# Latent norms: one folded pair of rows for u2, and the first norm's own pair put on between the value blocks

**Profiler page.** The page is one execution under the profiler, slowest core; times in us unless marked ns, Lnnn a source line. Parts: engine busy times, 40 slices in busy tenths (PEclk is TensorE's granted clock), DMA queues, the critical chain, the costliest instruction groups (busy, mean ns, idle before and its releaser), DMA issues.

```text
span 2049.0 us, 22920 instructions
## 1 busy us (share of the span) xinstructions
PE 1851.6 (90%) x8148; PEld 1195.8 (58%) x8148; DVE 1342.7 (66%) x2645; ACT 284.8 (14%) x660; POOL 960.1 (47%) x1028
## 2 busy tenths in 40 slices
PE   5978799989899969998999999995789899979996
PEld 2756744457544436997888888883554333324442
DVE  1121476689758868999989886668986513335677
ACT  0120010036400001111110010004650000000000
POOL 1020027567645522325536556677766646535540
PEclk8999899989999989999999999997999999989998
DMA  8995638888899997548998999998889989999995
GB/s 360 366 378 204 256 139 301 279 318 298 287 349 329 318 365 257 187 165 303 338 373 327 394 341 405 406 396 278 273 296 410 399 326 409 410 409 398 409 409 217
DMA packets 166676, 670.19 MB, mean 327 GB/s; under 512 B 19340, under 2 KB 19468, under 8 KB 160940
## 3 DMA queue, kind: packets, MB, share of 16 engines
q0 software_dynamic: 112480, 410.79, 54.4%
q1 hardware_dynamic: 50352, 245.91, 30.7%
q10 hardware_dynamic: 3744, 12.14, 1.6%
HBM read 659.27 MB, written 7.39 MB: 325 GB/s over the span
## 4 chain that ended last, share of the span: by engine, by line
DMA 25%; PE 23%; DVE 20%; issue 16%; POOL 15%; POOLq 0%; ACTq 0%; ACT 0%; DVEq 0%
PE psum L858 13%; POOL arena L523 13%; DMA arena<-in_expert_u_dram,arena 12%; DMA arena<-in_expert_v_dram,arena 9%; DVE arena L1341 4%; DVE psum L1585 3%; PE psum L907 2%; PE psum L659 2%; PE psum L823 2%; DVE arena L1531 2%; DMA arena<-in_w_ada_dram 2%; POOL arena L518 2%; DVE arena L1527 1%; DVE arena L1627 1%; PE psum L634 1%
## 5 line engine op out<-in xcount | busy, mean ns | idle before, releaser
L1341 DVE CUSTOM_DVE_ANT_0 arena<-arena 128x1024 f32<-128x1024 f32 x384 | 462.3, 1225 | 197.7 <-DMA arena<-in_expert_u_dram,arena 190.9
L523 POOL DMA_INDIRECT arena<-in_expert_u_dram,arena x384 | 471.1, 1227 | 168.6 <-issue 98.9
L1585 DVE SCALAR_TENSOR_TENSOR psum<-arena,psum 128x1024 f32<-128x1024 f32 x254 | 327.2, 1288 | 221.2 <-DMA arena<-in_expert_v_dram,arena 204.8
L523 POOL DMA_INDIRECT arena<-in_expert_v_dram,arena x384 | 390.0, 1016 | 169.7 <-issue 102.5
L795 PE MATMUL psum<-arena 128*128 128x256 f32 x2048 | 444.5, 380 | 5.9 <-DMA arena<-in_expert_uT_dram 5.9
L858 PE MATMUL psum<-arena 128*128 128x512 f32 x1024 | 445.4, 595 | 2.0 <-DMA arena<-in_expert_v_dram 2.0
L795 PEld LDWEIGHTS psum<-arena 128*128 128x128 f32 x2048 | 389.7, 191 | 59.5 <-issue 6.3
L858 PEld LDWEIGHTS psum<-arena 128*128 128x128 f32 x1024 | 193.7, 191 | 257.0 <-issue 255.6
L518 POOL COPY arena<-arena 128x4 uint32 (+1 forms) x192 | 60.6, 316 | 425.1 <-DVE psum L1585 180.6
L938 PE MATMUL psum<-arena 128*128 128x128 f32 x1280 | 152.4, 280 | 4.8 <-issue 3.1
L938 PEld LDWEIGHTS psum<-arena 128*128 128x128 f32 x1280 | 149.0, 196 | 7.0 <-issue 6.3
(11 more groups left out here) (175 smaller groups left out, 1472.7 us busy)
## 6 DMA issues: line engine op xcount, KB each, us to landing
arena<-in_expert_uT_dram SPq DMA_DIRECT2D x128, 512.0 KB
arena<-in_expert_v_dram SPq DMA_DIRECT2D x128, 512.0 KB
arena<-in_w_in_dram SPq DMA_DIRECT2D x16, 2048.0 KB, 11.4
arena<-in_w_ada_dram SPq DMA_DIRECT2D x12, 2048.0 KB, 8.8
arena<-in_w_query_dram SPq DMA_DIRECT2D x8, 2048.0 KB, 17.0
arena<-in_w_in_dram SPq DMA_DIRECT2D x16, 512.0 KB, 6.3
arena<-in_w_o_dram SPq DMA_DIRECT2D x4, 2048.0 KB
arena<-in_expert_u_dram,arena POOLq DMA_INDIRECT x384
```

The lines of the kernel that those rows point to most:

```text
L523: pool.indirect_dma_start(slots[b], None, table[0], bass.IndirectOffsetOnAxis(ap=NUM[side][:, b:b + 1], axis=0)).then_inc(land, 16)
L1341: dve.tensor_tensor_reduce(UR[b], UR[b], U2B[e], 1.0, 0.0, ALU.mult, ALU.add, DOT[:, b:b + 1]).then_inc(u_free, 1)
L1585: dve.scalar_tensor_tensor(ys, row, weight, ys, ALU.mult, ALU.add).then_inc(v_free, 1)
```

**Timings so far.**

| | us |
|---|---|
| median of 3 runs | 2054.41 (2049.19 to 2054.97) |
| the profiled execution, own time | 2050.8 |
| its span | 2049.0 |
| TensorE busy | 1851.6 (90%) |
| VectorE busy | 1342.7 (66%) |
| GpSimd busy | 960.1 (47%) |
| ScalarE busy | 284.8 (14%) |

**Task.**

```python
def layer_norm(x, g, b):
    mu = jnp.mean(x, axis=-1, keepdims=True)
    var = jnp.mean(jnp.square(x - mu), axis=-1, keepdims=True)
    return (x - mu) * lax.rsqrt(var + LN_EPS) * g + b

sh1, sc1, ga1, sh2, sc2, ga2 = jnp.split(mods, 6, axis=-1)
...
x = layer_norm(ALPHA * x + ga1 * (merged @ w_o), ln1_g, ln1_b)
u2 = x * (1 + sc2) + sh2
x = layer_norm(ALPHA * x + ga2 * peer(u2, w_query, sub_keys, expert_u, expert_v), ln2_g, ln2_b)
```

**Modification.** For tiles 1 to 4 the first norm stops after subtracting the mean and dividing by the deviation; this goes to `x1_d`. u2 is formed with one pair of rows, gain times scale and shift times scale plus the modulation's shift, made by `fold` in three operations after the first latent merge block. `lift` puts the first norm's gain and shift on the four reloaded tiles, after 96 of the 128 value rows of tile 2; it reads two more rows, broadcast over 128 partitions (512 KB each) by loads placed beside those of the last norm.

```diff
--- before.py
+++ after.py
@@ -217,6 +217,7 @@
         PRM2 = [[at(2048 + 1024 * i, D) for i in range(3)], [at(34816 + 1024 * i, D) for i in range(3)]]
         HOT_J, HOT_I = [[at(8192 + 1024 * (i + n), BATCH, NKEYS) for i in (0, 2)] for n in (0, 1)]
         COLUMNS = UT[:, :, 2 * P:3 * P]
+        LN1 = [UT[:, :, t * P:(t + 1) * P] for t in DENSE]
         DIGITS = {e: [at(2 * P * d, HK), at(2 * P * d + P, HK)] for d, e in enumerate(DENSE)}
 
         small = [47104]
@@ -317,7 +318,7 @@
         dgelu_out, spread_done, spread_out = sem("dgelu_out"), sem("spread_done"), sem("spread_out")
         hot_i, hot_j = sem("hot_i"), sem("hot_j")
         gated, placed = sem("gated"), sem("placed")
-        product = sem("product")
+        product, folded, lifted = sem("product"), sem("folded"), sem("lifted")
         zero_set, rank_done, rank_out = sem("zero_set"), sem("rank_done"), sem("rank_out")
         cols_ready, summed = sem("cols_ready"), sem("summed")
 
@@ -464,6 +465,9 @@
                 if n == NKEYS + KEYHALF + RING:
                     sp.wait_ge(ring_out, NKEYS + KEYHALF)
                     load_norm(1)
+                    for dst, src in zip(LN1, (ln1_g, ln1_b)):
+                        sp.dma_start(dst, src[0:1, :].rearrange("a (k c) -> a k c", c=P).partition_broadcast(P)
+                                     ).then_inc(prm2_in, 16)
                     for e in ENDING[1:]:
                         load_x1(e)
                 if n >= RING:
@@ -1240,12 +1244,16 @@
                 dve.wait_ge(step, base + 3)
                 dve.tensor_scalar(MV[:, 1:2], MV[:, 1:2], EPS, None, ALU.add).then_inc(step, 1)
 
-            def normed(step, base, out, gain, shift, sqrt_sem, sqrt_count):
+            def centred(step, base, out, sqrt_sem, sqrt_count):
 
                 dve.wait_ge(sqrt_sem, sqrt_count)
                 dve.reciprocal(RSTD[:, 1:2], RSTD[:, 0:1]).then_inc(step, 1)
                 dve.wait_ge(step, base + 5)
                 dve.tensor_scalar(out, out, MV[:, 0:1], RSTD[:, 1:2], ALU.subtract, ALU.mult).then_inc(step, 1)
+
+            def normed(step, base, out, gain, shift, sqrt_sem, sqrt_count):
+
+                centred(step, base, out, sqrt_sem, sqrt_count)
                 dve.wait_ge(step, base + 6)
                 dve.tensor_tensor(out, out, gain, ALU.mult).then_inc(step, 1)
                 dve.wait_ge(step, base + 7)
@@ -1482,6 +1490,8 @@
                                       ALU.mult).then_inc(merge_step, 1)
                     dve.wait_ge(merge_step, 2 * d + 1)
                     dve.tensor_tensor(MT[s][:, i, :], sg[:, 0, :], sg[:, 1, :], ALU.add).then_inc(merge_step, 1)
+                    if s == 1 and i == 0:
+                        fold()
                     if s == 1:
                         values(MERGE_ROWS * i, MERGE_ROWS * (i + 1))
                 for e in tiles:
@@ -1497,13 +1507,40 @@
                     dve.scalar_tensor_tensor(xr, xb, ALPHA, xr, ALU.mult, ALU.add).then_inc(ln_step, 1)
                     dve.wait_ge(ln_step, base + 2)
                     statistics(ln_step, base + 2, xr)
-                    normed(ln_step, base + 2, xr, PRM[s][1], PRM[s][2], sqrt_done, e + 1)
-                    dve.wait_ge(ln_step, base + 10)
-                    dve.tensor_tensor(u2, xr, PRM[s][3], ALU.mult).then_inc(ln_step, 1)
-                    dve.wait_ge(ln_step, base + 11)
-                    dve.tensor_tensor(u2, u2, PRM[s][4], ALU.add).then_inc(ln_step, 1)
+                    if s == 0:
+                        normed(ln_step, base + 2, xr, PRM[s][1], PRM[s][2], sqrt_done, e + 1)
+                        dve.wait_ge(ln_step, base + 10)
+                        dve.tensor_tensor(u2, xr, PRM[s][3], ALU.mult).then_inc(ln_step, 1)
+                        dve.wait_ge(ln_step, base + 11)
+                        dve.tensor_tensor(u2, u2, PRM[s][4], ALU.add).then_inc(ln_step, 1)
+                    else:
+                        centred(ln_step, base + 2, xr, sqrt_done, e + 1)
+                        dve.wait_ge(ln_step, base + 8)
+                        dve.wait_ge(folded, 3)
+                        dve.tensor_tensor(u2, xr, PRM[s][3], ALU.mult).then_inc(ln_step, 2)
+                        dve.wait_ge(ln_step, base + 10)
+                        dve.tensor_tensor(u2, u2, PRM[s][4], ALU.add).then_inc(ln_step, 2)
                     if s == 1:
                         values(8 * MERGE_ROWS + NORM_ROWS * (e - 1), 8 * MERGE_ROWS + NORM_ROWS * e)
+
+            def fold():
+
+                gain, shift, scale2, shift2 = PRM[1][1:]
+                dve.wait_ge(prm_in[1], 80)
+                dve.tensor_tensor(shift, shift, scale2, ALU.mult).then_inc(folded, 1)
+                dve.wait_ge(folded, 1)
+                dve.tensor_tensor(shift2, shift2, shift, ALU.add).then_inc(folded, 1)
+                dve.tensor_tensor(scale2, scale2, gain, ALU.mult).then_inc(folded, 1)
+
+            def lift():
+
+                dve.wait_ge(prm2_in, 128)
+                for n, e in enumerate(ENDING[1:]):
+                    x1 = X1B[e].rearrange("p (k c) -> p k c", c=P)
+                    dve.wait_ge(x1_in[e], 16)
+                    dve.tensor_tensor(x1, x1, LN1[0], ALU.mult).then_inc(lifted, 1)
+                    dve.wait_ge(lifted, 2 * n + 1)
+                    dve.tensor_tensor(x1, x1, LN1[1], ALU.add).then_inc(lifted, 1)
 
             def rank_keys(e, qg):
 
@@ -1545,8 +1582,10 @@
                     dve.wait_ge(summed, ROUNDS)
                 else:
                     dve.wait_ge(v_free, HK * (1 + e // 2) + GROUP)
-                dve.wait_ge(prm2_in, 48 if e == 0 else 96)
+                dve.wait_ge(prm2_in, 48 if e == 0 else 128)
                 dve.wait_ge(x1_in[e], 16)
+                if e:
+                    dve.wait_ge(lifted, 2 * (TILES - 1))
                 dve.tensor_tensor(y, y, prm[0], ALU.mult).then_inc(fin_step, 1)
                 dve.wait_ge(fin_step, base + 1)
                 dve.scalar_tensor_tensor(x1, x1, ALPHA, y, ALU.mult, ALU.add).then_inc(fin_step, 1)
@@ -1691,6 +1730,7 @@
             groups(2, SCORED_GROUPS, GROUPS, GATE_ROUNDS // 2)
             weigh(2)
             late_values(0, FINISH_AFTER)
+            lift()
             finish(1)
             late_values(FINISH_AFTER, HK)
             for e in ENDING[2:]:
```

**After the run.** The edit cost 1.1% of the run time.

| | before | after |
|---|---|---|
| median, us | 2054.41 (2049.19 to 2057.15, 5 runs) | 2073.23 (2068.67 to 2091.19, 5 runs) |
| ratio to before | 1 | 1.0109, 95% interval 1.0078 to 1.0139 |
| profiled execution, own time, us | 2050.8 | 2091.19 |
| its span, us | 2049.0 | 2089.4 |

The changed kernel is slower by 1.1%.

A forecast was written before the change was run, and what follows sets the result against it. VectorE and TensorE alternating in the latent norms, then TensorE without idle time and DMA near full in the last stage: -5 + 2.7 + about 1.5, taken as -1 us from 2054.4, gave 2053.5 us, range 2046 to 2061.

The forecast's parts named there:

- The loads cost 2.7 us: Last stage, 1620 to 1850 us: two 512 KB broadcasts, 1.05 MB at DMA share 0.99, cost 2.7 us that TensorE cannot recover.
- The norms give 5 us: Four latent norms: two VectorE operations fewer per tile save 2.5 us at the first tile and 2.5 at the last.
- The fold is absorbed: Beside value gathers: three added operations, 3.7 us, cost nothing, as VectorE was busy 53.09 of 80 us.
- The lift costs about 1.5 us on VectorE: Tile 2, last stage: eight operations, 9.8 us, pause the gathers, which catch up at 1.385 us a row, losing 1 to 3.
- The rival named in the prediction: Tile 2's finish takes the whole lift, 9.8 us, as gathers stop on full buffers: about 2062 us; slower given 0.18.

**Why the prediction was wrong.**

The kernel was forecast at 2053.5 us, between 2046 and 2061, and most likely unchanged; it took 2073.23 us, 1.1% over before.

**The main cause is the shape of two loads.** The lift's gain and shift are broadcast into eight pieces of 512 bytes per partition, 2048 pieces (2080 packets in the profile), and stand in SyncE's queue ahead of the residual loads and of the ring that feeds TensorE. That queue and the gathers' queue moved equal numbers of packets (1875 and 1872 in 20 us), so it was held an estimated 22.2 us by 1.05 MB, and TensorE waited 27.5 us for the next block of expert values where it had waited 0.6. From the loads to TensorE's last product it took 266.1 us, 246.6 before. Put on the kernel before by themselves, with no operation that reads them, the loads gave a ratio of 1.0078 (1.0053 to 1.0102). With contiguous destinations the changed kernel was at 1.0018 (0.9984 to 1.0053), and with the same small pieces issued by ScalarE's queue at 1.0034 (1.0007 to 1.0061).

The Trainium skill, page "DMA: Bandwidth & Descriptors", section "Queues, rings and completion order", says that each transfer engine goes round the queues that have work and changes over only at packet borders. The equal counts here agree with it, and so do those of three queues at once when the small pieces were issued by ScalarE's queue: 1024, 1022 and 1022 packets in 20 us. The same page, section "Specifications", puts the smallest transfer for line rate at 512 B; the trace agrees roughly, since the total rate fell from 409 to 391 GB/s while the small pieces ran.

Step by step:

- **The loads cost 2.7 us, 1.05 MB at the total rate of 389 GB/s.** This step failed. It counted the bytes and not the packets, although the diff shows the destination in pieces of 128 numbers, and it left out what stands behind the loads in their queue. From the loads' place to TensorE's last product the traces took 17 to 20 us more with small pieces ahead of the ring (264.0 to 266.1 us against 246.6), and only 1.3 to 1.6 us more with the same bytes in contiguous rows (247.9 and 248.1). For 4 KB pieces 2.7 us would have been of the right order. TensorE's wait for the ring grew by 26.9 us in the changed kernel, and some of it was given back, since gathered rows landed during the stall: behind the loads TensorE waited 10.9 us for such rows before and 4.1 after.
- **The norms give 5 us.** The saving is there where the norms are, but the whole did not get faster by it. TensorE set the pace of the middle tiles, as forecast: 14.6 us from one tile's transposes to the next. Behind the last tile, the transposes followed those before by 8.73 us, against 10.81 with the long norm: 2.1 us. From the first w_o product to VectorE's first ranking of tile 1, the two traces whose w_o starts early took 93.1 us with the old norm and 86.7 with the short one; of those whose w_o starts late, the one with the old norm took 84.1 and the five with the short one 81.4 to 82.7. From the first w_o product to the first product of the value stage it took 788.7 to 796.6 us in the six traces with the short norm, and 798.0 and 802.2 in the two with the old one. Yet without lift and loads the ratio was 1.0004 (0.9977 to 1.0031), which has room for 2 us but hardly for 5, and no gain at all fits it as well. What takes the saving away is open.
- **The fold is absorbed.** Its reason was weak: the busy share of VectorE was read from 680 to 760 us, and the fold ran at 593 us. There VectorE stood 12.4 us for rows still landing, which the prediction had not seen. That wait is not the loss: with the fold moved to where the rows had landed, the ratio was 1.0113 (1.0076 to 1.0151), no less than the changed kernel's 1.0109. Whether the three operations themselves cost anything is not shown, since no run has the short norms without them.
- **The lift costs about 1.5 us on VectorE, or 9.8 if the gathers stop.** No cost could be told apart. The lift did make more rows wait landed: 25 to 27 were taken back to back in the five traces with it, at most 12 in the three without. A finish took 8.0 us, not 9. But from TensorE's last product to the end the traces show 19.3 to 21.2 us with the lift, and 19.1, 21.7 and 21.8 us without it. The rival named in the prediction, at 2062 us, was about this step and was not the cause.

Not explained: the w_o products of the latent section start at 725 and 727 us in two traces and at 740 to 750 us in six. One of the six is the kernel before with only the late loads added, which up to there does the same work, so a late start does not need the change. Late are five of the six traces with the fold and one of the two without it; whether the fold makes a late start more frequent cannot be told from one trace of each kernel. The kernel before itself ranged from 2050.74 to 2067.64 us in 20 runs. The traces of before and after alone would have charged 25 us to the fold there. Open too is the rest of the loss: the loads alone gave 0.8% of the 1.1%, and the intervals of the two (1.0053 to 1.0102 and 1.0078 to 1.0139) overlap, so a remainder is not shown.

**What to carry to other kernels.**

Count a load in packets as well as in bytes, by the contiguous piece on the side that is cut finer, and look at what stands behind it in the same queue: beside a gather the queue got an equal number of packets here, not an equal number of bytes. A broadcast into a strided hole of an old buffer was cheap here only where nothing urgent followed it in the queue; a contiguous place or another engine's queue took the delay away. And before a trace's difference in one stage is charged to the change, look whether another kernel with that stage untouched shows it too.

**What the runs showed of the hardware.**

- DMA queues with work moved equal numbers of packets, whatever their size: 1122 and 1123 in 20 us with 4 KB pieces on both, 1872 and 1875 with 512 byte pieces on one, and 1024, 1022 and 1022 on three queues, one of them with 512 byte pieces. The bytes of the first two cases were 4.08 and 4.08 MB, and 6.82 and 0.97 MB.
- Issuing is not always cheap: with the two loads of small pieces ahead of them, the next four loads took 24.52 us to issue in place of 1.86, and SyncE issued no ring load meanwhile.
- The same small pieces on ScalarE's queue took 4.2% of the transfer engines' time over 90 us and left the ring's wait at 1.73 us.
